# Prompt mixing: the squarings of the inverse in half steps, even and odd heads in turns on four quadrants

**Profiler page.** How to read it: one execution, slowest core, us unless ns; L and a number is a source line. 1 busy time by engine, 2 the same in 40 slices (tenths; PEclk the granted TensorE clock), 3 DMA queues, 4 the chain that set the end, 5 groups by cost and what they waited for, 6 DMA issues and landing times. The chain is left out here.

```text
span 1882.3 us, 41252 instructions
## 1 busy us (share of the span) xinstructions
PE 1739.7 (92%) x17079; PEld 1487.6 (79%) x17079; DVE 1131.4 (60%) x1885; ACT 682.7 (36%) x1483; POOL 496.8 (26%) x399
## 2 busy tenths in 40 slices
PE   6999997888999999898799997999999989999997
PEld 5899995566666666666678876999999978888886
DVE  6611034557666656656434589656666555889797
ACT  2222112344444544544332225222322234453443
POOL 0000002322232132121200012555555431436302
PEclk9999997899999999999899998999999999999999
DMA  5553230111111110111406331444444477667642
GB/s 195 193 192 98 75 98 24 53 37 52 65 49 41 38 49 17 61 51 38 128 26 233 95 131 45 130 129 134 135 139 139 138 246 273 209 214 250 224 130 100
DMA packets 158031, 219.96 MB, mean 117 GB/s; under 512 B 34470, under 2 KB 96574, under 8 KB 156824
## 3 DMA queue, kind: packets, MB, share of 16 engines
q1 hardware_dynamic: 156524, 212.62, 34.6%
q0 software_dynamic: 1328, 4.78, 0.6%
HBM read 152.75 MB, written 65.43 MB: 116 GB/s over the span
## 5 line engine op out<-in xcount | busy, mean ns | idle before, releaser
L1657 PE MATMUL c_p<-c_d_b_hi,c_d_a_hi 128*128 128x512 f32 x448 | 175.8, 392 | 8.2 <-DVE c_d_b_lo L1430 6.5
L1657 PE MATMUL c_p<-c_d_b_hi,c_d_a_lo 128*128 128x512 f32 x448 | 175.3, 391 | 0.0
L1657 PE MATMUL c_p<-c_d_b_lo,c_d_a_hi 128*128 128x512 f32 x448 | 175.3, 391 | 0.0
L1617 PE MATMUL c_p<-c_T_hi,c_up_op_hi 128*128 128x288 f32 x512 | 113.0, 300 | 12.0 <-DVE c_T_lo L1327 8.4
L1186 ACT ACTIVATE c_d_a_hi<-c_a_raw 128x512 fp32r<-128x512 f32 x112 | 70.3, 627 | 125.6 <-PE c_p L1657 106.5
L1617 PE MATMUL c_p<-c_T_lo,c_up_op_hi 128*128 128x288 f32 x512 | 112.6, 299 | 0.0
L1617 PE MATMUL c_p<-c_T_hi,c_up_op_lo 128*128 128x288 f32 x512 | 112.5, 299 | 0.0
L323 ACT ACTIVATE a_o<-a_pO 128x308 f32<-128x308 f32 (+1 forms) x80 | 32.7, 408 | 219.8 <-PE a_pO L462 202.8
L1424 DVE TENSOR_TENSOR c_d_a_lo<-c_a_raw,c_d_a_hi 128x512 fp32r<-128x512 f32 x112 | 89.0, 794 | 38.4 <-ACT c_d_a_hi L1186 38.0
L1657 PEld LDWEIGHTS c_p<-c_d_b_hi,c_d_a_hi 128*128 128x128 f32 x448 | 84.6, 189 | 27.8 <-issue 10.3
L462 PE MATMUL a_pO<-a_wh,a_hT_hi 128*128 128x308 f32 x576 | 96.0, 309 | 9.4 <-DVE a_hT_lo L390 9.0
(11 more groups left out here) (512 smaller groups left out, 4475.4 us busy)
## 6 DMA issues: line engine op xcount, KB each, us to landing
c_a_raw<-scratch_ops SPq DMA_DIRECT2D x112, 256.0 KB, 3.4
c_d_r<-w_down SPq DMA_DIRECT2D x96, 256.0 KB, 4.2
c_up_raw<-w_up SPq DMA_DIRECT2D x32, 512.0 KB, 5.3
scratch_ops<-c_hid SPq DMA_DIRECT2D x64, 256.0 KB, 2.5
scratch_ops<-c_h_sum SPq DMA_DIRECT2D x48, 256.0 KB, 2.0
scratch_p<-a_o SPq DMA_DIRECT2D x72, 154.0 KB, 1.8
m_pr<-w_in SPq DMA_DIRECT2D x8, 1232.0 KB, 8.0
m_pr<-scratch_p SPq DMA_DIRECT2D x8, 1232.0 KB, 5.4
```

Source lines behind the costliest of these rows:

```text
L1617: last = pe.matmul(pS[U.slot[j, m]][:, h, 0:PIECE], w[:, k, :], x[:, k, PIECE * h:PIECE * h + PIECE], start=m in (1, 2, 5) and k == 0 and ...
L1657: last = pe.matmul(bank, d_a[G.a_slot(a)][x][:, P * p:P * p + P], d_b[b % DB_RING][w][:, :], start=m in (1, 2, 5) and j == 0 and n == 0, s ...
```

**Old kernel.**

- median of 3 runs: 1891.11 us (1883.77 to 1899.21)
- profiled execution, span: 1882.3 us
- TensorE busy: 1739.7 us, 92%
- VectorE busy: 1131.4 us, 60%
- ScalarE busy: 682.7 us, 36%
- GpSimd busy: 496.8 us, 26%
- TensorE busy, 700 to 750 us (a full prompt tile): 45.76 us of 50
- VectorE, ScalarE, GpSimd busy there: 31.77, 24.93, 12.77 us of 50

**Reference program.**

```python
def step(S, inp):
    r_t, w_t, k_t, v_t, kk_t, a_t = inp
    sa = jnp.einsum('bhij,bhj->bhi', S, -kk_t)
    S = S * w_t[..., None, :] + sa[..., :, None] * (kk_t * a_t)[..., None, :] + v_t[..., :, None] * k_t[..., None, :]
    return S, jnp.einsum('bhij,bhj->bhi', S, r_t)

S, ys = lax.scan(step, s0.astype(f32), xs)
```

```python
s = jnp.einsum('bqhd,bkhd->bhqk', q_nope, k_nope) + jnp.einsum('bqhr,bkr->bhqk', q_rope, k_rope)
s = jnp.where(mask, s.astype(jnp.float32) * ATTN_SCALE, NEG_INF)
p = jax.nn.softmax(s, axis=-1).astype(v.dtype)
return jnp.einsum('bhqk,bkhd->bqhd', p, v)
```

**Patch.** For full tiles the heads are split into even and odd ones. The odd heads run half a level behind: while TensorE works step T of the even heads, it works step X of the odd heads' previous level, and while it works step X of the even heads, it works step T of the odd ones. The products of the two jobs are issued in turns. Step X now writes to the other half of the partitions than it reads, so X changes sides with each level; T stays on its side. Hence T and X together use four quadrants. On odd levels A must lie on the other side, and GpSimd makes an exchanged copy of it, in the tile OT, which is free then. Every eviction is split in two: VectorE evicts T of the even heads in step T and of the odd heads in step X, ScalarE evicts X of the even heads in step X and of the odd heads in the next step T; a step "newton_last" has the odd heads' last X. After five levels X lies exchanged, and the scan reads it and z on that side. The 16-row tile is done as before.

```diff
--- before.py
+++ after.py
@@ -1925,6 +1925,7 @@
                 steps += [step for step in late if step[0] in ("lora", "turn_lora")]
                 late = [step for step in late if step[0] not in ("lora", "turn_lora")]
             steps += attend("score", v + 2) + outputs[v] + late
+        steps += [("newton_last", i, levels)]
         v = levels + 1
         for c in range(2):
             steps += [("scan_z", i, c)] + attend("weights", v) + [("scan_sa", i, c)] + pair(v)
@@ -1992,6 +1993,7 @@
         Pb = [M["ring"][:, 1 + i, :] for i in range(2)]
         PTb = [M["ring"][:, 3 + i, :].rearrange("p (k n) -> p k n", n=P) for i in range(2)]
         OT = sb("b_OT", [P, PAIRS, P])
+        IAs = heads(OT[:, :, :].rearrange("p k n -> p (k n)"))
         qnT = sb("b_qnT", [P, 3, P])
         sm, pm = sb("b_sm", [P, HEADS, META]), sb("b_pm", [P, HEADS, META])
         pmT = sm[:, :, :].rearrange("p h m -> p (h m)")
@@ -2027,6 +2029,10 @@
         def by_pair(row):
 
             return row.rearrange("p (k g d) -> p g k d", k=PAIRS, g=2)
+
+        def crossed(n, c, times):
+
+            return rows_of(n, c ^ times % 2 if n == P else c)
 
         def four(bank, n, rows=None):
 
@@ -2092,6 +2098,21 @@
                         last = pe.matmul(bank[C, CHUNK * h:CHUNK * h + m], lhs[C, h, 0:m], rhs[C, h, 0:m],
                                          start=True, stop=True)
                 J.filled(last)
+
+            def staggered(i, *jobs):
+
+                banks = [J.fill(pe, (i, *job)) for job in jobs]
+                for k in range(PAIRS):
+                    for ck in range(2):
+                        for at, (name, v, g) in enumerate(jobs):
+                            h, x = 2 * k + g, XA if v else X0
+                            C = crossed(P, ck, v)
+                            lhs, rhs = (x, IAs if v % 2 else IA) if name == "T" else (F, x)
+                            to = C if name == "T" else crossed(P, ck, v + 1)
+                            ends[at] = pe.matmul(banks[at][to, CHUNK * k:CHUNK * k + CHUNK], lhs[C, h, :], rhs[C, h, :],
+                                                 start=True, stop=True)
+                for at in range(len(jobs)):
+                    J.filled(ends[at])
 
             for step, i, v in schedule("tensor"):
                 t0, n = TILES[i]
@@ -2209,7 +2230,7 @@
                                 C = rows_of(n, ck)
                                 pe.matmul(out[out_rows(n, ck, h % 2), h % 2, h // 2, :], lhs[C, h, 0:min(n, CHUNK)], V[C, HD * h:HD * h + HD],
                                           start=lhs is CM and h < 2, stop=False, skip_group_check=True)
-                if step == "newton_t":
+                if step == "newton_t" and n < P:
                     if v:
                         J.wait_taken(pe, (i, "X", v - 1))
                     else:
@@ -2218,14 +2239,36 @@
                         for g in range(2):
                             J.wait_taken(pe, (i, "XC", g))
                     both_chunks(i, "T", v, n, XA if v else X0, IA)
-                if step == "newton_x":
+                elif step == "newton_t":
+                    if v:
+                        J.wait_taken(pe, (i, "X", v - 1, 0))
+                        J.wait_taken(pe, (i, "T", v - 1, 1))
+                        if v == 1:
+                            pe.wait_ge(S("IA_crossed"), 2 * i)
+                        staggered(i, ("T", v, 0), ("X", v - 1, 1))
+                    else:
+                        J.wait_taken(pe, (i, "A", 0))
+                        J.wait_taken(pe, (i, "XC", 0))
+                        staggered(i, ("T", 0, 0))
+                if step == "newton_x" and n < P:
                     J.wait_taken(pe, (i, "T", v))
                     both_chunks(i, "X", v, n, F, XA if v else X0)
+                elif step == "newton_x":
+                    J.wait_taken(pe, (i, "T", v, 0))
+                    if v:
+                        J.wait_taken(pe, (i, "X", v - 1, 1))
+                    else:
+                        pe.wait_ge(S("A1_taken"), i + 1)
+                        J.wait_taken(pe, (i, "XC", 1))
+                    staggered(i, ("X", v, 0), ("T", v, 1))
+                if step == "newton_last":
+                    J.wait_taken(pe, (i, "T", v - 1, 1))
+                    staggered(i, ("X", v - 1, 1))
                 if step in ("scan_z", "scan_sa", "scan_s"):
                     m = chunk_no(i, v)
                     R = rows_of(n, v)
                 if step == "scan_z":
-                    if v == 0:
+                    if v == 0 and n < P:
                         J.wait_taken(pe, (i, "X", LEVELS[n] - 1))
 
                     pe.wait_ge(S("state_ready"), m + 1)
@@ -2239,10 +2282,14 @@
                         out = bank[HD * (h % 2):HD * (h % 2) + HD, HD * (h // 2):HD * (h // 2) + HD]
                         pe.matmul(out, kt[R, cols], p_[R, 2 * W + HD * h:2 * W + HD * h + HD],
                                   start=h < 2, stop=False, skip_group_check=True)
+                    if v == 0 and n == P:
+                        for g in range(2):
+                            J.wait_taken(pe, (i, "X", LEVELS[n] - 1, g))
                     pe.wait_ge(S("zr_ready"), m + 1)
+                    Q = crossed(n, v, LEVELS[n])
                     for h in range(HEADS):
-                        last = pe.matmul(bank_sa[out_rows(n, v, h % 2), HD * h:HD * h + HD], XA[R, h, 0:min(n, CHUNK)],
-                                         zr[R, HD * h:HD * h + HD], start=True, stop=True)
+                        last = pe.matmul(bank_sa[out_rows(n, v, h % 2), HD * h:HD * h + HD], XA[Q, h, 0:min(n, CHUNK)],
+                                         zr[Q, HD * h:HD * h + HD], start=True, stop=True)
                     J.filled(last)
                     if i:
                         times_state(Y, RT, n, v).then_inc(S("y_state"), 1)
@@ -2424,6 +2471,15 @@
                 if s == "shift_diff":
                     pool.wait_ge(S("sh_diff"), i + 1 - EARLY)
                     pool.tensor_tensor(prev[0:n, 0:C_RWKV], prev[0:n, 0:C_RWKV], M["mu"][0:n, :], ALU.mult).then_inc(S("sh_mu"), 1)
+                if s == "grams" and n == P:
+
+                    J.wait_taken(pool, (i, "A", 0))
+                    pool.wait_ge(S("A1_taken"), i + 1)
+                    if i >= 2:
+                        J.wait_filled(pool, (i - 1, "OT"))
+                    for ck in range(2):
+                        pool.tensor_copy(IAs[crossed(P, ck, 1), :, :], IA[rows_of(P, ck), :, :]).then_inc(S("IA_crossed"), 1)
+                        pool.wait_ge(S("IA_crossed"), 2 * (i - 1) + ck + 1)
                 if s == "turn" and i:
 
                     pool.wait_ge(S("q_ready"), i)
@@ -2579,18 +2635,22 @@
                     act.activation(BT[:, :, 0:n], four(bank, n, P), ACT.Copy).then_inc(S("BTp_out"), 1)
                     J.taken(act.activation(BTn[:, :, 0:n], four(bank, n, P), ACT.Copy, scale=-1.0), (i, "BT"))
                     act.wait_ge(S("BTp_out"), i + 1)
-                if s == "newton_x":
+                if s == "newton_x" and n < P:
                     bank, m = J.take(act, (i, "X", v)), min(n, CHUNK)
                     J.taken(act.activation(XA[0:n, :, 0:m], heads(bank[0:n, :])[:, :, 0:m], ACT.Copy), (i, "X", v))
+                if n == P and (s == "newton_x" or (s == "newton_t" and v) or s == "newton_last"):
+                    name, g = ((i, "X", v, 0), 0) if s == "newton_x" else ((i, "X", v - 1, 1), 1)
+                    bank = J.take(act, name)
+                    J.taken(act.activation(XA[:, g:HEADS:2, :], heads(bank[:, 0:PAIRS * CHUNK]), ACT.Copy), name)
                 if s == "scan_z":
                     m = chunk_no(i, v)
-                    R = rows_of(n, v)
+                    Q = crossed(n, v, LEVELS[n])
                     act.wait_ge(S("z_ready"), m + 1)
 
                     if v == 0 and i >= 2:
                         act.wait_ge(S("rw_out"), i - 1)
                     for g in range(2):
-                        last = act.activation(by_pair(zr[R, :])[:, g], Z[out_rows(n, v, g), g], ACT.Copy, scale=-1.0)
+                        last = act.activation(by_pair(zr[Q, :])[:, g], Z[out_rows(n, v, g), g], ACT.Copy, scale=-1.0)
                     last.then_inc(S("zr_ready"), 1)
                 if s == "scan_s" and v == 1:
 
@@ -2764,11 +2824,17 @@
                                 last.then_inc(S("A1_taken"), 1)
                             else:
                                 J.taken(last, (i, name, g))
-                if s == "newton_t":
+                if s == "newton_t" and n < P:
                     bank = J.take(dve, (i, "T", v))
                     J.taken(dve.scalar_tensor_tensor(F[0:n, :, 0:m], heads(bank[0:n, :])[:, :, 0:m], -1.0,
                                                      twice_c[0:n, 0:m].unsqueeze(1).to_broadcast([n, HEADS, m]),
```

(6 more changed lines are left out.)

**After the run.** The kernel now needs 1.3% more time.

| | before | after |
|---|---|---|
| median | 1890.18 us | 1922.07 us |
| ratio to before, 95% interval | | 1.0133 (1.009 to 1.0177) |
| profiled execution, span | 1882.3 us | 1920.5 us |
| eight full tiles, in the profiled execution | 555.6 us | 582.9 us |

The change made the kernel slower by 1.3%. The ratio compares the means of the fast runs alone (three of the four after), so it stands for 25 us, while the medians of all runs are 32 us apart.

The account below looks back on a forecast made before the run. The prediction took TensorE to set the pace in prompt mixing: 41 us saved, less 14 us to the softmax wait and 5 us to ring banks, left 22 us of 1891, so 1868 us, 8 times in 10 between 1848 and 1889.

Parts of the forecast that it names:

- Four quadrants run these small products at twice the pace: TensorE's squaring steps in prompt mixing: joint steps of 0.51 us replace 1.08 us steps, saving 41 us over eight tiles.
- A shorter T step is swallowed by the wait for the softmax, 14 us: T steps between scores and weights: three of five counted as lost, 0.57 us each, 14 us over eight tiles.
- Banks of the ring and evictions, 5 us: Three-bank ring, from tile five: T's second bank waits for a transposed-weights copy, 0.3 us on half the steps, 5 us.
- 19 us back to waits: TensorE's predicted waits: 14 us of T steps lost to the softmax wait and 5 us for the ring's banks.
- the sum: Whole kernel: 41 us saved, less 14 us and 5 us of waits, leaves 22 us of 1891, giving 1868 us.
- The way to the other side: Joint steps: every stage waits 0.6 us more for ScalarE; 80 stages cost 48 us against 41 saved, ending about 1898 us.
- GpSimd's exchanged copy of A is hidden: GpSimd's copy of A in the squarings: needed only two steps later, so it was given no cost.

**Why the prediction was wrong.**

The forecast was 1868 us, 22 us less; measured were 1922 us, 32 us more (25 us, 1.3%, by the means that the ratio compares). In the changed kernel TensorE works a joint step: the product T for one half of the heads and X for the other half, 32 passes at once on four quadrants, with results in two banks of the ring of three. The main cause: these steps brought TensorE new waits that took back most of the saved work, and with more idle time its clock fell to half more often, which turned the rest into a loss. In the profiled executions, over the eight full tiles (555.6 to 582.9 us):

- TensorE's idle time rose by 27 us, from 57.8 to 85.1 us.
- The time lost to the clock (one less the granted share, times the length of each tile) rose by 36 us, from 13.8 to 50.0 us. This is the most that it can be, as it counts idle stretches too.
- Against these stands the work saved, about 33 us (below). 27 + 36 - 33 is 30, and the tiles grew by 27.

Another 7 us of the 38 between the profiled executions lie ahead of the full tiles, at a clock of 0.60 in place of 0.70, in work that the change doesn't touch. A run of the changed kernel with the jobs of a step one after the other had 0.70 there and none of these 7 us; whether they belong to the change is open.

Point by point:

1. **Four quadrants run these small products at twice the pace: right in the main.** A joint step of 32 passes took 0.62 us from its start to the next group's (718.06 to 718.68 us), where a step took 1.08 us before. The forecast had 0.51 us, read from another step of 32 passes. A wait ahead of the step isn't the reason: a step that began without one took 0.62 us too (672.60 to 673.22 us). With nine steps of 0.62 us and two half steps of 0.54 us a tile saves 4.1 us, or 33 us in all, instead of 41.
2. **A shorter T step is swallowed by the wait for the softmax, 14 us: wrong place, wrong size.** The time in which TensorE waited for the exponentials rose only from 13.7 to 17.1 us. The new waits stand ahead of the squarings themselves: 5.6 us before, 46 us after.
3. **Banks of the ring and evictions, 5 us: the right mechanism, far too small.** A joint step needs two banks of three and both evictions back. It waited 15.0 us for the copy of the keys (before, 11.3 us were spent on that copy behind a T step), 12.7 us for copies of transposed weights (all of it in tiles 5 to 8, as forecast), and 6.9 us for VectorE. Where the forecast gave 19 us back to waits, they took 27. How much is the ring's: with the same idle passes in both kernels, and the clock so at 0.97 to 1.00 in both, the changed kernel's tiles 1 to 4 were 1.9 us shorter than those of the kernel before, and 12.4 us shorter when the odd heads had a bank of their own.
4. **The clock was left out of the sum: the step that failed.** With 33 us saved and 27 us waited the full tiles would be some 6 us shorter, a gain still, so the clock is what made it a loss. The sum had no term for it, though the page before showed TensorE at 0.94 to 1.00 in these tiles. After the change a 2.08 us wait in tile 3 was followed by some 6 us at half clock, and a product of the low-rank step that nobody touched took 801 ns on average instead of 618. Idle passes in tiles 1 to 4 brought the clock from 0.81 to 0.93 up to 0.97 to 1.00 and these tiles from 264.2 to 253.1 us, while the same passes in the kernel before made them 4.6 us longer. The Trainium skill's page "TensorE: Matmul & The Clock Gate", under "What's actually happening", says that the array runs at half rate by default and that activity releases it. The trace agrees: 0.50 in the stretch behind that wait, 1.00 in all four tiles with the idle passes and the extra bank.
5. **The way to the other side was named, with a false price.** It was said that each stage might wait 0.6 us more for ScalarE, 48 us in all, to end at 1898 us. The waits grew by 27 us, little over half of that; the clock made the rest and more.
6. **GpSimd's exchanged copy of A is hidden: right, as far as the traces show.** The copy was in when tiles 1 to 4, with a bank for the odd heads and idle passes, took 242.5 us, 7.8 under before, and the trace of the changed kernel shows no wait of TensorE for GpSimd in the full tiles.

The sum itself slips by one: 1891 less 22 is 1869.

The strongest check on the pace: with the two jobs of a joint step one after the other, which gives the saved work back, the kernel took 1915 us, not 1963. It has nearly all of the new waits (78 us idle in the tiles, 85 with the pace), and with more work between them the clock cost 33 us in place of 50: by these figures most of what the pace saved went to half clock. The Trainium skill's page "TensorEngine Tiling (Array Packing)", under "PSUM Bottleneck", says that tiling speeds up TensorE but not PSUM evacuation. The trace agrees: an eviction of half size takes 380 ns on ScalarE where the whole took 597, so the two halves take 160 ns more, and the stage still has to wait for them.

What stays open is tiles 5 to 8, 13 us over before in the changed kernel: TensorE is idle 50.5 us there in place of 33.6, and the clock costs up to 18 us in place of 4.5. Their scores fill the bank that tiles 1 to 4 could spare, so no run took the ring's wait away. With idle passes behind the waits for free banks the idle time came down to 32.7 us and the clock to 0.97 on average, but the passes themselves are 21 us of work, and the four tiles were still 12 us over before.

**What to carry to other kernels.**

Shorter work ahead of an unchanged wait is idle time, and idle time can cost twice, once as itself and once as half clock for the work behind it: price a change by the chain of evictions and free banks first, and give the clock a term of its own in the sum. A step that runs two jobs at once needs two banks and two evictions at once; give the second job a bank outside the ring before counting on the pace. Idle passes are a cheap test of whether a loss is the clock's: here four tiles became 11 us shorter with 21 us more work in them, and the kernel before, which had little half clock, became longer.

**What the runs showed that was not expected.**

- The time of one and the same program follows its mean granted clock from execution to execution: the changed kernel took 1903.8 us at 0.955 and 1922.3 us at 0.944; the kernel before took 1880.4 us at 0.972 and 1893.9 us at 0.962. Of 1.1 points of clock, 21 us of 1920, the time showed 18.
- 24 products of 128x128 a tile, 5.3 us of TensorE's work, made the first full tile of the changed kernel, 63.2 us long, 4.3 us shorter (58.85).
- Doing VectorE's two operations on the next tile's shifted rows later, 2.0 us each, cost some 39 us over the kernel without that move (1905.99 to 1944.75 us), more than any other edit tried.
